# A transformer layer on eight cores: table copy on another queue, head normalisation on VectorE, output weights in two steps, norms on VectorE

**Profile.** How to read it: one execution, slowest core, us unless ns; L and a number is a source line. 1 busy time by engine, 2 the same in 40 slices (tenths; PEclk the granted TensorE clock), 3 DMA queues, 4 the chain that set the end, 5 groups by cost and what they waited for, 6 DMA issues and landing times.

```text
span 1844.2 us, 27260 instructions; the slowest of 8 cores (1829.6 to 1844.2 us)
## 1 busy us (share of the span) xinstructions
PE 1635.0 (89%) x10774; PEld 1008.9 (55%) x10774; DVE 498.9 (27%) x821; ACT 316.7 (17%) x523; POOL 161.2 (9%) x164
## 2 busy tenths in 40 slices
PE   4999975998989982888999999999999999999980
PEld 1688845455555541444444444444444488888870
DVE  0062100044444531688210110110110111111167
ACT  0211101144333330254200000000000000000032
POOL 2100000000000010111101001000000001000023
PEclk9999987999999995999999999999999999999995
DMA  9999793133333188442655858454454254554433
GB/s 144 164 166 157 118 95 87 44 62 64 70 73 68 41 131 170 101 152 103 119 87 79 127 86 132 75 86 69 76 85 69 46 160 73 88 93 64 64 115 114
DMA packets 154948, 180.61 MB, mean 98 GB/s; under 512 B 54687, under 2 KB 105119, under 8 KB 154312
## 3 DMA queue, kind: packets, MB, share of 16 engines
q0 software_dynamic: 62992, 114.30, 40.1%
q1 hardware_dynamic: 91832, 64.57, 13.6%
HBM read 270.03 MB, written 27.82 MB: 162 GB/s over the span
## 4 chain that ended last, share of the span: by engine, by line
PE 77%; DVE 7%; issue 4%; DMA 3%; another core or an unknown queue 3%; ACT 3%; SPq 2%; POOL 1%; DVEq 0%; ACTq 0%; POOLq 0%
PE psf L336 71%; DMA xTo<-xTo 2%; SPq L292 2%; DVE Y L363 2%; PE psf L848 1%; DVE xr L932 1%; DVE stats_c L934 1%; DVE xr L363 1%; POOL ocatT L894 1%; DMA xc<-xo 1%; PE psf L676 1%; PE psf L675 1%; PE psf L699 0%; ACT Y L359 0%
## 5 line engine op out<-in xcount | busy, mean ns | idle before, releaser
L336 PE MATMUL psf<-x1T,gu 128*128 128x512 bf16 x2816 | 608.3, 379 | 1.1 <-ACT x1T L982 1.1
L336 PEld LDWEIGHTS psf<-x1T,gu 128*128 128x128 bf16 x2816 | 275.4, 98 | 333.1 <-issue 1.5
L336 PE MATMUL psf<-xTo,ring 128*128 128x512 bf16 x640 | 158.7, 390 | 0.0
L1009 DVE TENSOR_TENSOR hTa<-psf,sgt 128x512 bf16<-128x512 f32 x64 | 44.3, 691 | 392.6 <-PE psf L336 388.6
L1006 ACT ACTIVATE sgt<-psf 128x512 f32<-128x512 f32 x88 | 52.5, 597 | 541.6 <-PE psf L336 540.4
L336 PE MATMUL psf<-ring,xTh 128*128 128x256 bf16 x1024 | 114.4, 275 | 33.0 <-DVE vst L286 32.9
L336 PE MATMUL psf<-xTh,ring 128*128 128x512 bf16 x512 | 128.4, 383 | 0.0
L336 PEld LDWEIGHTS psf<-ring,xTh 128*128 128x128 bf16 x1024 | 100.7, 99 | 46.3 <-issue 33.8
L336 PE MATMUL psf<-wdA,hTa 128*128 128x256 bf16 x1024 | 117.0, 273 | 0.0
L336 PE MATMUL psf<-wdB,hTa 128*128 128x256 bf16 x1024 | 117.0, 273 | 0.0
L336 PEld LDWEIGHTS psf<-wdA,hTa 128*128 128x128 bf16 x1024 | 100.2, 98 | 11.8
(11 more groups left out here) (151 smaller groups left out, 1473.0 us busy)
## 6 DMA issues: line engine op xcount, KB each, us to landing
gu<-wgu POOLq DMA_DIRECT2D x44, 1024.0 KB, 8.6
wdA<-wd POOLq DMA_DIRECT2D x16, 704.0 KB, 16.0
wdB<-wd POOLq DMA_DIRECT2D x16, 704.0 KB, 15.8
xTh<-xTh POOLq DMA_DIRECT2D x8, 1024.0 KB, 37.2
ring<-winqk POOLq DMA_DIRECT2D x8, 1024.0 KB, 9.6
woc<-wout POOLq DMA_DIRECT2D x8, 1024.0 KB, 34.0
Y<-x1d SPq DMA_DIRECT2D x8, 1024.0 KB, 12.5
vd<-vst SPq DMA_DIRECT2D x96, 64.0 KB, 8.0
```

The source lines that it names most:

```text
L336: return [(lambda e, ps, k=k: e.matmul(ps, lhsT=lhs(k), rhs=rhs(k), start=(k == 0), stop=(k == n - 1))) for k in range(n)]
L1009: S.op("dve", lambda e: e.tensor_tensor(out=hT_ap(f_, slice(tb * 512, (tb + 1) * 512)), in0=ps, in1=sgt[tb][:, :], op=ALU.mult), reads=[bn ...
```

**Starting point.**

- time, median of 3: 1842.66 us
- profiled execution, time: 1845.82 us
- its span on the slowest core: 1844.2 us (cores 1829.6 to 1844.2)
- busy, TensorE / VectorE / ScalarE / GpSimd: 1635.0 / 498.9 / 316.7 / 161.2 us
- TensorE's granted clock, mean of that core: 0.956
- chain of waits, shares: TensorE 77%, VectorE 7%, issue 4%, DMA 3%, unknown queue 3%, ScalarE 3%
- last load of `xTo` in that chain: 11.04 to 57.14 us
- pieces of the second norm in that chain: one each 9.8 us, 1768 to 1828 us

**Task.**

```python
hcat = x @ w_in                              # (B,S,4608): q,k,v of 8 heads | u,v gates | q of 4 memory heads
o_dil = dilated_mixture_attn(q, k, v, rel_bias)   # windows (128,1), (512,4), (2048,16), merged by denominators
o_sg  = gelu(u) * (tril(w_s) @ layer_norm(gelu(v)) + b_s)   # in chunks of 128 tokens
o_mem = softmax(q_m @ k_m.T / sqrt(128)) @ v_m              # 256 memory tokens, k_m, v_m = mem @ w_kv
mix = concat([o_dil, o_sg, o_mem]) @ w_out
x = layer_norm(alpha * x + mix)              # first norm
f = (silu(x @ w_gate) * (x @ w_up)) @ w_down # d_model 2048, d_ff 5632
x = layer_norm(alpha * x + f)                # second norm
```

**Change tried.** The table copy `tz` is issued by ScalarE instead of SyncE. A head's reciprocal denominators are formed in `acc` itself, and the product is taken by VectorE after the second score unit of the next head (for the last head at once) instead of by GpSimd at the end of the head. Of the four blocks of output weights only the first is loaded during head 6; the other three start in head 7, after its V and the residual `xc0` have arrived. Both norms are computed by VectorE alone in two passes (subtract mean and multiply by gain; multiply by 1/deviation and add bias); in the output projection a tile is normalised inside the next tile's matmuls and transposed one tile later still, with two buffers `xb`. At the start the first weight piece is split in two, the constants are loaded after the second v-gate weights, the bias table is formed after the first v-gate pass, and each u bank finishes by itself. `norm_g` and `norm_b` exist already and are the two passes.

```diff
+        xb = [A("xb0", [128, 2048], BF16, 152 * K), A("xb1", [128, 2048], BF16, 156 * K)]
...
-        def rstd(mv, mn):
+        def sdev(mv, mn):
             S.op("dve", lambda e: e.tensor_scalar_add(out=mv[:, 2:3], in0=mv[:, 1:2], scalar1=LN_EPS), reads=[mn], writes=[mn])
             S.op("act", lambda e: e.sqrt(out=mv[:, 2:3], in_=mv[:, 2:3]), reads=[mn], writes=[mn])
+
+        def recip(mv, mn):
             S.op("dve", lambda e: e.reciprocal(out=mv[:, 2:3], in_=mv[:, 2:3]), reads=[mn], writes=[mn])
...
+        XTO = [f"xTo_{s}" for s in range(9)]
...
+        KS = [range(0, 1), range(1, 2)] + [range(2 * i, 2 * i + 2) for i in range(1, 8)]
+        for s in range(9):
+            ks = slice(KS[s][0], KS[s][-1] + 1)
...
+        ub = [nextbank() for _ in range(8)]
+
+        def u_mms(e, ks, gs):
+            ins = None
+            for k in ks:
+                for g, tb in gs:
+                    ins = e.matmul(psf[ub[2 * g + tb]][:, :], lhsT=uw[:, k, g * 128:(g + 1) * 128],
+                                   rhs=xTo[:, k, tb * 512:(tb + 1) * 512], start=(k == 0), stop=(k == 15))
+            return ins
+        GT = [(g, tb) for g in range(4) for tb in range(2)]
+        ubn = [f"ps{b}" for b in ub]
+        for s in range(8):
+            S.op("pe", lambda e, s=s: u_mms(e, KS[s], GT), reads=[f"u_{s}", f"xTo_{s}"],
+                 writes=ubn if s == 0 else (), cont=ubn if s else ())
+        for gt in GT:
+            S.op("pe", lambda e, gt=gt: u_mms(e, KS[8], [gt]), reads=["u_8", "xTo_8"], cont=[ubn[2 * gt[0] + gt[1]]])
...
-              "s_c0", writes=["identf", "validf", "relx", "ohs"])
+              "s_c0", reads=["ring3"], writes=["identf", "validf", "relx", "ohs"])
...
-              "s_c1", writes=["ln_g", "ln_b", "bsbc", "wsTf", "trilf"])
+              "s_c1", reads=["ring3"], writes=["ln_g", "ln_b", "bsbc", "wsTf", "trilf"])
...
+        run_all([vg_group(0, t) for t in range(8)])
+        load_ring(2, d_winv, 2)
+        load_xTh(2)
...
+        S.alias(["ohs", "relx", "relx32", "relrep", "gsb", "identf"], ["xTh0"])
...
-            rstd(mv_b[:, t, :], f"lnmv{t}")
+            sdev(mv_b[:, t, :], f"lnmv{t}")
 
         def sg_B(t):
+            recip(mv_b[:, t, :], f"lnmv{t}")
...
-        S.dma("sp", plain_dma(bass.AP(d_tz, 0, [[TZROW, 24], [385, 128], [1, 384]]),
+        S.dma("act", plain_dma(bass.AP(d_tz, 0, [[TZROW, 24], [385, 128], [1, 384]]),
                               bass.AP(d_g, 0, [[GROW, 24], [0, 128], [1, 384]])), "s_tz", reads=["g"], writes=["tz"])
...
-        def load_wo(c):
+        def load_wo(c, after=()):
             S.dma("pool", [cast_dma(woc[c][:, 8 * i:8 * i + 8, :],
                                     d_wout.ap()[c].rearrange("p (k c) -> p k c", c=512)[:, 8 * i:8 * i + 8, :]) for i in range(2)],
-                  f"s_wo{c}", writes=[f"wo{c}"])
+                  f"s_wo{c}", reads=after, writes=[f"wo{c}"])
...
+        def head_norm(h):
+            S.op("dve", lambda e: e.tensor_tensor(out=ocatT[:, h, :], in0=acc[:, 0, :], in1=acc[:, 1, :], op=ALU.mult),
+                 reads=["acc"], writes=[f"oc{h}"])
...
+                if h > 0 and i == 1:
+                    head_norm(h - 1)
+                if h == 7 and i == 1:
+                    for c in range(1, 4):
+                        load_wo(c, ["Vt16", "xc0_0"])
...
-                    for c in range(4):
-                        load_wo(c)
+                    load_wo(0)
             units[-1][1]()
             stream.emit(1000)
-            S.op("act", lambda e: e.activation(out=rdh[:, :], in_=acc[:, 1, :], func=AF.Ln), reads=["acc"],
-                 writes=["st0", "st1", "st0b", "st1b"])
-            S.op("act", lambda e: e.activation(out=rdh[:, :], in_=rdh[:, :], func=AF.Exp, scale=-1.0),
-                 reads=["st0", "st1"], writes=["st0", "st1"])
-            S.op("pool", lambda e, h=h: e.tensor_tensor(out=ocatT[:, h, :], in0=acc[:, 0, :], in1=rdh[:, :], op=ALU.mult),
-                 reads=["acc", "st0", "st1"], writes=[f"oc{h}"])
+            S.op("act", lambda e: e.activation(out=acc[:, 1, :], in_=acc[:, 1, :], func=AF.Ln), reads=["acc"], writes=["acc"])
+            S.op("act", lambda e: e.activation(out=acc[:, 1, :], in_=acc[:, 1, :], func=AF.Exp, scale=-1.0),
+                 reads=["acc"], writes=["acc"])
+            if h == 7:
+                head_norm(7)
...
-            for g in gs:
+            run_mms(gs[0], 16)
+            if t >= 2:
+                tr1_tile(t - 2)
+            if t >= 1:
+                ln1_B(t - 1)
+            for g in gs[1:]:
                 run_mms(g, 16)
 
-        def ln1_tile(t):
-            xn = f"xr{t % 3}"
+        def ln1_A(t):
             S.op("dve", lambda e: e.bn_aggr(out=mv_c[:, t, 0:2], in_=stats_c[:, t, :, :].rearrange("p c s -> p (c s)")),
                  reads=[f"lnst{t}"], writes=[f"lnmv{t}"])
-            rstd(mv_c[:, t, :], f"lnmv{t}")
+            sdev(mv_c[:, t, :], f"lnmv{t}")
+
+        def ln1_B(t):
+            xn = f"xr{t % 3}"
             mv, mn = mv_c[:, t, :], f"lnmv{t}"
-            nshift(mv, mn)
-            pieces = [(xr[t % 3][:, 0:768], slice(512, 1280), [xn], "pool"),
-                      (xr[t % 3][:, 768:1536], slice(1280, 2048), [xn + "b"], "dve"),
-                      (xc0[:, t, :], slice(0, 512), [f"xc0_{t}"], "dve")]
-            for ap, cs, names, eng in pieces:
-                n_scale(ap, mv, names, mn)
-            for ap, cs, names, eng in pieces:
-                n_vec("dve", ap, ln1g[:, cs], ALU.mult, names, "ln_g")
-                n_vec(eng, ap, ln1b[:, cs], ALU.add, names, "ln_b")
-            for ap, cs, names, eng in pieces[1:] + pieces[:1]:
-                S.op("act", lambda e, ap=ap, cs=cs: e.copy(out=xb[:, cs], in_=ap), reads=names, writes=["xb"])
+            recip(mv, mn)
+            x, xn_ = xb[t % 2], f"xb{t % 2}"
+            pieces = [(xc0[:, t, :], slice(0, 512), [f"xc0_{t}"]), (xr[t % 3][:, 0:768], slice(512, 1280), [xn]),
+                      (xr[t % 3][:, 768:1536], slice(1280, 2048), [xn + "b"])]
+            for ap, cs, names in pieces:
+                norm_g(ap, mv, ln1g[:, cs], names, mn)
+                norm_b(ap, ap, mv, ln1b[:, cs], names, names, mn)
+                S.op("act", lambda e, ap=ap, cs=cs: e.copy(out=x[:, cs], in_=ap), reads=names, writes=[xn_])
...
         for t in range(8):
             wo_mm(t)
-            if t >= 1:
-                tr1_tile(t - 1)
-            ln1_tile(t)
+            ln1_A(t)
+        tr1_tile(6)
+        ln1_B(7)
...
-            rstd(mv_d[:, t, :], f"mv2_{t}")
+            sdev(mv_d[:, t, :], f"mv2_{t}")
 
         def ln2_B(t):
             mn = f"mv2_{t}"
             mv = mv_d[:, t, :]
             rows = slice(t * 128, (t + 1) * 128)
-            nshift(mv, mn)
-            pieces = [(Y5[:, :, t, :], 1280, 3, [f"Y{c}_{t}" for c in range(5, 8)], "pool"),
-                      (Y1[:, 0:2, t, :], 256, 2, [f"Y{c}_{t}" for c in range(1, 3)], "dve" if t == 7 else "pool"),
-                      (Y1[:, 2:4, t, :], 768, 2, [f"Y{c}_{t}" for c in range(3, 5)], "dve"),
-                      (Y0[:, t:t + 1, :], 0, 1, [f"Y0_{t}"], "dve")]
-            for ap, lo, nc_, names, eng in pieces:
-                n_scale(ap, mv, names, mn)
-            for ap, lo, nc_, names, eng in pieces:
+            recip(mv, mn)
+            pieces = [(Y1[:, :, t, :], 256, 4, [f"Y{c}_{t}" for c in range(1, 5)]),
+                      (Y5[:, :, t, :], 1280, 3, [f"Y{c}_{t}" for c in range(5, 8)]),
+                      (Y0[:, t:t + 1, :], 0, 1, [f"Y0_{t}"])]
+            for ap, lo, nc_, names in pieces:
                 g_ap = ln2g[:, lo:lo + 256 * nc_].rearrange("p (c d) -> p c d", d=256)
                 b_ap = ln2b[:, lo:lo + 256 * nc_].rearrange("p (c d) -> p c d", d=256)
-                n_vec("dve", ap, g_ap, ALU.mult, names, "ln2")
-                n_vec(eng, ap, b_ap, ALU.add, names, "ln2")
-            for ap, lo, nc_, names, eng in pieces[2:] + pieces[:2]:
+                norm_g(ap, mv, g_ap, names, mn)
+                norm_b(ap, ap, mv, b_ap, names, names, mn)
```

More of the change, by code:

```diff
@@ L214, in build_program @@
         stt = [A("st0", [128, 512], F32, 195 * K), A("st1", [128, 512], F32, 197 * K)]
-        rdh = A("rdh", [128, 1024], F32, 195 * K)
         pTt = [A("pT0", [128, 512], BF16, 199 * K), A("pT1", [128, 512], BF16, 200 * K),
@@ L251, in build_program @@
         ln1b = A("ln1b", [128, 2048], F32, 144 * K)
-        xb = A("xb", [128, 2048], BF16, 152 * K)
-        stats_c = A("stats_c", [128, 8, 4, 6], F32, 156 * K)
-        mv_c = A("mv_c", [128, 8, 4], F32, 156 * K + 768)
+        xb = [A("xb0", [128, 2048], BF16, 152 * K), A("xb1", [128, 2048], BF16, 156 * K)]
+        stats_c = A("stats_c", [128, 8, 4, 6], F32, 204 * K)
+        mv_c = A("mv_c", [128, 8, 4], F32, 204 * K + 768)
         ln1g = A("ln1g", [128, 2048], F32, 196 * K)
@@ L370, in piece @@
             return handle.ap()[i].rearrange("p (k c) -> p k c", c=256)
-        for s in range(8):
```

(52 more changed lines are left out.)

**Forecast.** The prediction took TensorE to set the time through most of the kernel, with gains where it stands still and loads bounding the start; gains of 38, 17, 28, 13, 20 and 5 sum to 121 us, giving 1722; it stated 1724, 1698 to 1762.

**Outcome.** The kernel now needs 4.2% less time.

| | before | after |
|---|---|---|
| time, median | 1842.51 us (4 runs) | 1772.16 us (4 runs, fastest 1757.2) |
| ratio of the times | | 0.9581, 95% interval 0.9481 to 0.968 |
| span of core 6 | 1844.2 us | 1757.2 us |
| its mean granted clock | 0.956 | 0.970 |

The change makes the kernel 4.2% faster. On core 6 it takes 87 us away, 34 less than the prediction's sum.

The account below looks back on a forecast made before the run.

Parts of the forecast that it names:

- the prediction's sum: Gains forecast over all places in the kernel, 121 us with almost no overlap, giving 1722 us.
- Table copy: Stretch from 242 us: V stores stand behind the 4.5 MB copy in one queue; moved, they pass; gain 38 us.
- Heads: Attention, changes of head: GpSimd's normalisation holds the next scores' buffers; freed earlier, with VectorE's multiply later, gain 17 us.
- Last head: 668 to 756 us: 8 MB of output weights delay V; one block ahead, three behind removes the wait; gain 28 us.
- The limit that the prediction did price: Output projection: 6 MB more must land before the first projection tile ends, about 40 us.
- Start: Until about 57 us, load-bound: 1.3 MB of constants now start behind the weights; up to 8 us, counted as 5.
- First norm: Output projection: lagged transposes no longer wait, VectorE's 11.7 us a tile fits under TensorE's 12.7; gain 13 us.
- second norm: Last 44 us, TensorE idle: all on VectorE, a tile takes 7 us instead of 9.8; gain 20 us.
- The two failed steps: Last head, forecast to gain 28 us, and Start, forecast to gain 5 us.

**Why the prediction was right in direction and wrong in size.**

The main cause of the measured gain is that TensorE stopped waiting in two places. Moving the table copy alone to ScalarE's queue took the kernel before from 1843 to about 1814 us (ratio 0.984), and changing the head normalisation alone took it to about 1812 us (0.983). The two norms gave 12.5 and 19.1 us by the traces; they were not run by themselves. What held the change at 1757 us in its fastest execution (1772 in the median), where 1724 had been forecast, is mainly a dependency that the change itself makes in the last head: without it the fastest execution took 1731 us. The gains and losses by stage are those of one core, from 1844.2 to 1757.2 us.

- **Table copy, 38 us forecast: right, 33.4 measured.** The argument was that the stores stood behind the copy in one queue, and that the copy would hold its new engine only while it is issued. The issue took 1.3 us on ScalarE. With the copy alone moved, the DMA engines were as busy as before (0.86 against 0.85 of the time), and TensorE went from 21 busy us in 54 to 54 in 54. The Trainium skill (DMA: Bandwidth & Descriptors, section Queues, rings and completion order) says that SyncE and ScalarE each have rings of their own on the same DMA engines, which take turns between the rings packet by packet; the trace agrees, as the same transfers at the same load stop blocking each other.
- **Heads, 17 us forecast: right mechanism, size too small; 30.6 measured.** The reason was that the product held the buffers of the next head's scores. The sum took back 17 of the 26 us that TensorE stood idle; but a change of head cost 4.3 us of idling and also a granted clock of 0.96 over the whole head, and most of both went: 44.0 to 39.4 us a head. With this part alone in the kernel before, the waits at the seven changes fell from 27.4 to 5.7 us.
- **Last head, 28 us gain forecast: the step that failed; the stage became 5.4 us longer.** The prediction said that 8 MB of weights delay this head's V, and that with one weight block ahead and three behind V "that wait goes". V did come earlier: the issue of its last load took 4.4 us instead of 37.5. What TensorE stood behind, before, was the residual, whose load is issued after V: VectorE's first update waited for it until 724.9 us, 52 us into the head, and now it had landed 17 us into the head. But the late loads were ordered behind the residual by naming residual tile 0 as something they read. VectorE's first update of that tile is a write, so it waited until all 6 MB had landed, from 632 us, when the residual was there, to 673, and TensorE waited 48.8 us behind it. With a name of its own for that order, the last head took 43.6 us instead of 87.9 and the kernel 1731 us in its fastest execution, against 1757; with the weights in one step again three executions of four took 1749 to 1754 us, so as written the two steps were worth less than nothing. The limit that the prediction did price, that the weights must land before the first projection tile ends, is real: with the order mended TensorE waits 12.6 us for them there, and the last head and the projection together gain 36 us over the kernel before, where 28 and 13 had been forecast.
- **Start, 5 us gain forecast: wrong sign, 6.1 us lost.** The argument was that 1.3 MB of constants, loaded behind the weights, delay them no more. The u projection did end 7 us earlier, at 53.9 us. But the same change places the bias table's matmuls between the two v-gate passes, where TensorE reached them at 70 us, and the deferred constants came at 74 us, and the last of them at 91. VectorE, in order, held the copies of the table behind one of those constants. The prediction looked at what the constants delayed, and not at who needs them. With the table's matmuls one pass later the fastest execution took 1749.5 us instead of 1757.2, and the start ended at 145.5 us on this core, 5.3 earlier than before, which is the gain that had been forecast. The loss differs by core; this core's start is among the slowest.
- **First norm, 13 us, and second norm, 20 us: right.** 12.5 and 19.1 us. The tile of the second norm took 7.5 us where 7 was forecast, against 9.8 before.

The two failed steps, 33 and 11 us, make up more than the whole of the 34 us that were missing; the heads, which gave 14 us more than forecast, made up for part. That the fastest executions, 1757 to 1761 us, still came just inside the stated 1698 to 1762 is owed to those 14 us, and is luck. No run has both steps mended.

**What to carry to other kernels.**

When a load is held back by naming data that it "reads", the next writer of that data has to wait for the load: order by a name that nobody writes afterwards. When a load is late, look at what stands in front of it in its queue, and at what stands behind the instruction that waits for it. When transfers are deferred, list every instruction that needs them and check where it stands in its engine's order. A transfer that takes long belongs on another queue than the small stores whose buffers the matmuls need.

**What the runs showed of the hardware.**

A short wait of TensorE costs more than its length. At head changes with 4.3 us of idling in 44 the granted clock was 0.96 over the head, and the value matmuls right after a wait lasted 310 ns instead of 220; with 1.3 us of idling in 39.5 it was 1.00. So 3 us less idling made a head 4.5 us shorter. The windows of one head before and one after (length, busy us of TensorE, its weight loads, VectorE, ScalarE and GpSimd, clock, DMA share, GB/s):

```profile
411.00:455.00 44.00, 39.76 (x289) 22.72 (x288) 21.91 (x32) 17.59 (x29) 3.10 (x2) 0.96 0.32 66
418.00:457.50 39.50, 38.18 (x286) 22.13 (x291) 23.46 (x35) 17.13 (x28) 0.74 (x1) 1.00 0.37 74
```

A clock of 0.96 is a mean over the two levels, 1.2 and 2.4 GHz.

The issue of a load can itself hold a queue. One V load on SyncE's queue took 37.5 us to issue beside 8 MB of weight loads, and 34.9 us when the changed kernel loaded its weights in one step again; with three of the four weight blocks behind it the issue took 4.4 us. The residual's load stands further back in that queue and was issued only after it.

GpSimd's additions slowed VectorE's. In the first norm before, VectorE's addition lasted 2.38 us where the same size took 1.0 in the second norm after, and it ended 0.8 us after GpSimd's did:

```profile
791.56 2.44 POOL L363 TENSOR_TENSOR xr<-xr,ln1b 128x768 f32<-128x768 f32 x1 [12.00 <-DVE xr L363]
792.44 2.38 DVE L363 TENSOR_TENSOR xr<-xr,ln1b 128x768 f32<-128x768 f32 x1
```

The Trainium skill (SBUF — State Buffer, section SBUF: two separate sides) calls this an exclusive lock between a VectorE operation with two SBUF inputs and a GpSimd operation that reads SBUF; the row agrees. So a part of the gain in the norms is likely VectorE working undisturbed (not run by itself), which the prediction, pricing GpSimd's 2.1 us against VectorE's 0.96, had not looked for.
